# Convolution steps placed earlier, tap products behind their step, and four weight remainders on GpSimd

## What was changed

Three things are moved. In the first block's list, `conv_mean` and `conv_centre` come before and after the last `cgate` unit, `conv_var` and `conv_scale` after the second unit of `out1b`, `conv_gate` after its fourth, and `conv_cast` after the second unit of `g0`; the weight conversions inside `conv_scale` are dropped. The tap products of a step with two units are issued after the step's work, no longer between its two conversions. In the second mixer the remainders of units 8 to 11 are computed by GpSimd and no longer by VectorE, and ScalarE's square root (`conv_sd`) comes after the last copy of the probabilities (`probs`, 3).

```diff
@@ -133,20 +133,20 @@
     wide("cgate", CGATE, 1)
     pl.add("ret_out", "T", 3)
     wide("cgate", CGATE, 2)
+    pl.add("conv_mean", "T")
     wide("cgate", CGATE, 3)
+    pl.add("conv_centre", "T")
     wide("out1b", 0, 0, "w_ret_out", 1024)
-    pl.add("conv_mean", "T")
     wide("out1b", 0, 1, "w_ret_out", 1024)
-    pl.add("conv_centre", "T")
+    pl.add("conv_var", "T")
+    pl.add("conv_scale", "T")
     wide("out1b", 0, 2, "w_ret_out", 1024)
-    pl.add("conv_var", "T")
     wide("out1b", 0, 3, "w_ret_out", 1024)
-    pl.add("conv_scale", "T")
+    pl.add("conv_gate", "T")
     wide("g0", GL, 0)
     wide("g0", GL, 1)
-    pl.add("conv_gate", "T")
+    pl.add("conv_cast", "T")
     wide("g0", GL, 2)
-    pl.add("conv_cast", "T")
     wide("g0", GL, 3)
     wide("out0", 0, 0, "w_conv_out")
     wide("out0", 0, 1, "w_conv_out")
@@ -630,7 +630,6 @@
                     elif name == "conv_scale":
                         act.wait_ge(S["small_read"], small["conv"] + 2)
                         nc.scalar.activation(rtw, rtw, ACT.Sqrt).then_inc(S["conv_sd"], 1)
-                        heads(by[("g0", 0)]["u"] + 2)
                         act.wait_ge(S["conv_u"], 1)
                         nc.scalar.activation(tmpx8, cy[:, :, :], ACT.Tanh, scale=0.5).then_inc(S["conv_t"], 1)
                     elif name == "conv_gate":
@@ -798,13 +797,6 @@
                 u_tap0, u_tap1 = by[("glu_b", 1)]["u"], by[("conv_mean", 0)]["u"]
                 u_attn0, u_attn1 = by[("attn_start", 0)]["u"], by[("attn_act", 0)]["u"]
                 tap_share = [0.4 if u_attn0 <= u < u_attn1 else 1.0 for u in range(u_tap0, u_tap1)]
-
-                def due_taps(s):
-
-                    if u_tap0 <= s["u"] < u_tap1:
-                        known = 2 * TAPS * (s["j"] + 1 if s["name"] == "glu_a" else s["j"] if s["name"] == "glu_b" else 4)
-                        taps(min(known, int(taps_total * sum(tap_share[:s["u"] + s["nu"] - u_tap0]) / sum(tap_share))))
-
                 bc8 = lambda ap: ap.rearrange("p (o n) -> p o n", o=1).to_broadcast([P, KT, T])
 
                 def rotate_heads(x, t, heads_):
@@ -825,9 +817,6 @@
                 for s in steps:
                     name, j, n = s["name"], s["j"], s["n"]
                     if s["nu"]:
-                        rests(s["u"] + 2)
-                        if s["nu"] == 2:
-                            due_taps(s)
                         rests(s["u"] + s["nu"] + 1)
                         if name not in ("g0", "g1", "g2"):
                             dve.wait_ge(G["unit_done"], g0 + s["u"] + s["nu"])
@@ -923,7 +912,6 @@
                         dve.wait_ge(S["conv_sd"], 1)
                         own.link(V.reciprocal(rtw, rtw))
                         own.link(V.tensor_tensor(cy[:, :, :], cy[:, :, :], bc8(rtw), ALU.mult))
-                        rests(by[("g0", 0)]["u"] + 2)
                         for ft in range(KT):
                             ins = V.tensor_scalar(cy[:, ft, :], cy[:, ft, :], par["ln_g"][:, ft:ft + 1], par["ln_b"][:, ft:ft + 1], ALU.mult, ALU.add)
                             ins.then_inc(S["conv_u"], 1) if ft == KT - 1 else own.step(ins)
@@ -1019,8 +1007,9 @@
                         for t in range(NT):
                             x = Xr[:, t, j * CH:(j + 1) * CH]
                             V.tensor_tensor(x, A[t], x, ALU.add).then_inc(S["x_done"], 1)
-                    if s["nu"] == 1:
-                        due_taps(s)
+                    if s["nu"] and u_tap0 <= s["u"] < u_tap1:
+                        known = 2 * TAPS * (j + 1 if name == "glu_a" else j if name == "glu_b" else 4)
+                        taps(min(known, int(taps_total * sum(tap_share[:s["u"] + s["nu"] - u_tap0]) / sum(tap_share))))
         clear(nc, S)
 
 
@@ -1156,12 +1145,13 @@
 
 
 ACT2 = [("q", 0), ("kvsu", 0), ("g1", 0), ("sv", 0), ("exps", 0), ("probs", 0), ("exps", 1), ("cb", 0), ("probs", 1), ("exps", 2),
-        ("sgu", 0), ("probs", 2), ("exps", 3), ("conv_sd", 0), ("probs", 3), ("y_attn", 0), ("conv_hi", 0), ("sgu_t", 0), ("attn_t", 0), ("out", 0), ("out", 1)]
+        ("sgu", 0), ("probs", 2), ("exps", 3), ("probs", 3), ("conv_sd", 0), ("y_attn", 0), ("conv_hi", 0), ("sgu_t", 0), ("attn_t", 0), ("out", 0), ("out", 1)]
 HI2 = {("q", 0): 3, ("kvsu", 0): 5, ("g1", 0): 6, ("exps", 0): 8, ("probs", 0): 9, ("probs", 1): 10, ("attn_t", 0): 11}
 DVE2 = [("q", 0), ("kvsu", 0), ("tq", 0), ("sv", 0), ("tk", 0), ("ch", 0), ("masked", 0), ("cc", 0), ("masked", 1), ("taps", 0), ("cb", 0),
         ("values", 0), ("masked", 2), ("sgu", 0), ("values", 1), ("masked", 3), ("conv_mean", 0), ("values", 2), ("sgu_n", 0), ("conv_n", 0),
         ("values", 3), ("conv_lo", 0), ("sgu_t", 0), ("attn_n", 0), ("attn_t", 0), ("out", 0), ("out", 1)]
-LO2 = {("q", 0): 3, ("kvsu", 0): 5, ("sv", 0): 6, ("ch", 0): 7, ("conv_n", 0): 9, ("attn_t", 0): 10, ("out", 0): 11}
+LO2 = {("q", 0): 3, ("kvsu", 0): 5, ("sv", 0): 6, ("ch", 0): 7}
+POOL2 = range(8, 12)
 PLAN2, SRC2 = plan_second()
 U2 = PLAN2.units
 P2 = dict(b_ada=48, norm1_g=8, norm2_g=8, gain=8, conv_w=6, sgu_b=4, qg=64, kg=64, sink=8)
@@ -1595,10 +1585,18 @@
                          w, 1.0 / 64, S["a_rstd"])
                 pool.wait_ge(S["g_ss"], 1)
                 rstd(GRS, GSS, 8, 1.0 / 64, S["g_rstd"])
-                pool.wait_ge(S["y_sq"], 2)
-                rstd(YRS[:, 2:4], YSS[:, 2:4], 2, 1.0 / 256, S["y_rstd"])
-                pool.wait_ge(S["y_sq"], 4)
-                rstd(YRS[:, 0:2], YSS[:, 0:2], 2, 1.0 / 512, S["y_rstd"])
+                for u in POOL2:
+                    if u == 11:
+                        pool.wait_ge(S["y_sq"], 4)
+                        rstd(YRS[:, 0:2], YSS[:, 0:2], 2, 1.0 / 512, S["y_rstd"])
+                    g = g0 + u
+                    pool.wait_ge(G["lo_ready"], g)
+                    pool.wait_ge(G["hi_ready"], g + 1)
+                    nc.gpsimd.tensor_tensor(w_lo[:, g % NRAW, :], raw[:, g % NRAW, :], w_hi[:, g % NW, :].bitcast(F32),
+                                            ALU.subtract).then_inc(G["lo_ready"], 1)
+                    if u == 9:
+                        pool.wait_ge(S["y_sq"], 2)
+                        rstd(YRS[:, 2:4], YSS[:, 2:4], 2, 1.0 / 256, S["y_rstd"])
                 norm_early(nc, pool, env)
 
             @block.vector
@@ -1794,6 +1792,7 @@
                             V.tensor_tensor(w, A[t], g1[:, c], ALU.mult).then_inc(S["acc_read"], 1)
                             dve.wait_ge(S["acc_read"], n_out[j] + t + 1)
                             V.tensor_tensor(Xr[:, t, c], Xr[:, t, c], w, ALU.add).then_inc(S["x_done"], 1)
+        env["rests"][0] = g0 + U2
         clear(nc, S)
 
 
```

## The computation

```python
def conv_module(u_glu, gate, dw, db, ln_g, ln_b):
    a, b = jnp.split(u_glu, 2, axis=-1)
    v = a * jax.nn.sigmoid(b)
    y = conv(v, dw) + db                      # depthwise over the sequence, 31 taps
    mu = jnp.mean(y, axis=-1, keepdims=True)
    var = jnp.mean(jnp.square(y - mu), axis=-1, keepdims=True)
    y = (y - mu) * lax.rsqrt(var + EPS) * ln_g + ln_b
    return jax.nn.silu(y) * jax.nn.silu(gate)

# first block, each layer
y_conv = conv_module(...) @ w_conv_out
merged = g[0] * y_conv + g[1] * y_ret + g[2] * y_attn
x = x + merged @ w_out

# second block, each layer: the mixer
h = rms_norm(x) * (1 + sc1) + sh1
q, k, v, cb, cc, ch, su, sv = split(h @ w_in)
y_attn = sliding_window_attention(q, k, v, ...)
y_conv = cb * short_conv(cc * ch)             # 3 taps
y_sgu = chunked_spatial_gating(su, sv, ...)
merged = concat([rms_norm(y_attn), rms_norm(y_conv), rms_norm(y_sgu)])
x = x + g1 * (merged @ w_out)
```

## The kernel as it stood

| what | value |
|---|---|
| time, median of 3 runs | 3160.13 us (3158.51 to 3162.59) |
| profiled execution: its own time, its span | 3160.13 us, 3157.9 us |
| mean granted TensorE clock | 0.97 of full speed |
| TensorE matmuls busy | 2945.2 us (93%) |
| VectorE busy | 2303.7 us (73%) |
| ScalarE busy | 1484.3 us (47%) |
| GpSimd busy | 427.0 us (14%) |
| weight remainder on VectorE (L739), 128x2048 | x158, mean 2289 ns |
| weight upper part on ScalarE (L565), 128x2048 | x158, mean 1912 ns |
| VectorE busy in the stretch 400 to 480 us | 78.55 of 80 us |

### Its profile

How to read it: one execution, slowest core, us unless ns; L and a number is a source line. 1 busy time by engine, 2 the same in 40 slices (tenths; PEclk the granted TensorE clock), 3 DMA queues, 4 the chain that set the end, 5 groups by cost and what they waited for, 6 DMA issues and landing times. The chain is left out here.

```text
span 3157.9 us, 48895 instructions
## 1 busy us (share of the span) xinstructions
PE 2945.2 (93%) x19366; PEld 2694.8 (85%) x19366; DVE 2303.7 (73%) x4101; ACT 1484.3 (47%) x2301; POOL 427.0 (14%) x250
## 2 busy tenths in 40 slices
PE   6899998999999898999899999998799879999998
PEld 5798887888888787999789988887699879988887
DVE  4858996686899766793976677777599496556665
ACT  3354433434433344445654455554454574445554
POOL 0100000010000000697000000001189500000000
PEclk8999999999999999999999999999899999999999
DMA  6435554543455452555136677773245414555554
GB/s 196 162 127 187 201 200 148 191 172 130 177 200 200 165 183 86 172 183 174 41 141 233 221 246 246 272 269 125 101 162 183 133 46 161 185 180 193 193 193 160
DMA packets 125974, 547.95 MB, mean 174 GB/s; under 512 B 13715, under 2 KB 17972, under 8 KB 101300
## 3 DMA queue, kind: packets, MB, share of 16 engines
q1 hardware_dynamic: 125604, 544.30, 50.2%
q10 hardware_dynamic: 144, 0.52, 0.0%
HBM read 538.48 MB, written 6.29 MB: 173 GB/s over the span
## 5 line engine op out<-in xcount | busy, mean ns | idle before, releaser
L1979 PE MATMUL e_ps<-k_hhi,q_hi 128*128 128x256 f32 x2304 | 657.4, 285 | 0.1
L1979 PE MATMUL e_ps<-k_hlo,q_hi 128*128 128x256 f32 x2304 | 653.1, 283 | 0.0
L1979 PE MATMUL e_ps<-k_hhi,q_lo 128*128 128x256 f32 x2304 | 653.0, 283 | 0.0
L2259 DVE TENSOR_TENSOR q_lo<-q_raw,q_hi 128x1024 fp32r<-128x1024 f32 x394 | 483.0, 1226 | 184.1 <-ACT q_hi L2068 183.1
L2068 ACT ACTIVATE q_hi<-q_raw 128x1024 fp32r<-128x1024 f32 x538 | 564.8, 1050 | 4.0 <-DMA q_raw<-up 2.8
L739 DVE TENSOR_TENSOR k_wlo<-k_raw,k_whi 128x2048 fp32r<-128x2048 f32 x158 | 361.1, 2289 | 149.2 <-ACT k_whi L565 149.1
L1979 PEld LDWEIGHTS e_ps<-k_hhi,q_hi 128*128 128x128 f32 x2304 | 444.0, 193 | 0.6 <-DVE k_hlo L2286 0.5
L1979 PEld LDWEIGHTS e_ps<-k_hlo,q_hi 128*128 128x128 f32 x2304 | 443.8, 193 | 0.0
L1979 PEld LDWEIGHTS e_ps<-k_hhi,q_lo 128*128 128x128 f32 x2304 | 443.3, 192 | 0.0
L565 ACT ACTIVATE k_whi<-k_raw 128x2048 fp32r<-128x2048 f32 x158 | 301.3, 1912 | 240.5 <-PE f_psA L423 93.2
L1960 POOL TENSOR_TENSOR q_lo<-q_raw,q_hi 128x1024 fp32r<-128x1024 f32 x144 | 370.8, 2588 | 79.4 <-ACT q_hi L2068 79.0
(11 more groups left out here) (351 smaller groups left out, 5398.2 us busy)
## 6 DMA issues: line engine op xcount, KB each, us to landing
k_raw<-ws SPq DMA_DIRECT2D x180, 1024.0 KB, 4.8
q_raw<-down SPq DMA_DIRECT2D x288, 512.0 KB, 3.5
q_raw<-up SPq DMA_DIRECT2D x256, 512.0 KB, 3.6
k_x<-ada SPq DMA_DIRECT2D x48, 512.0 KB, 3.7
e_ada<-ada SPq DMA_DIRECT2D x48, 512.0 KB, 5.2
out<-k_x SPq DMA_DIRECT2D x3, 1024.0 KB, 4.3
k_x<-out SPq DMA_DIRECT2D x3, 1024.0 KB, 6.9
k_x<-x SPq DMA_DIRECT2D x2, 1024.0 KB, 5.9
```

Source lines behind the costliest of these rows:

```text
L1979: last = nc.tensor.matmul(psD(n), w, h, start=kt == 0 and i == 0, stop=kt == KT - 1 and i == 2)
L2259: V.tensor_tensor(lo[:, i % RING, :], raw[:, i % RING, :], hi[:, i % RING, :].bitcast(F32), ALU.subtract).then_inc(S["lo_dve"], 1)
```

## A guess before measuring

TensorE was taken to set the pace, stopping only where a VectorE and ScalarE chain comes late. Gains of 0.6 + 2 + 0.8 us, doubled, about 7 us, gave 3153 us, range 3138 to 3163.

## On the chip

Run time went up by 1.1%.

The changed kernel takes 3195.56 us (median of 4 runs, 3193.82 to 3198.13) against 3159.32 us for the kernel before. The ratio is 1.0112, 95% interval [1.0093, 1.0131]: slower, by 36 us. Over all 29 of its runs the changed kernel has a median of 3194.8 us (3182.5 to 3202.4), so a difference of a few us between two kernels is not clear by the times alone. The profiled execution took 3199.72 us with a span of 3197.9 us.

What follows compares the result with a forecast made beforehand.

Steps and rivals of the forecast that it cites:

- The end of the convolution chain: End of each first-block layer: the 8.0 us wait goes, new weight waits come, 0.6 us won per layer.
- the second new wait: TensorE's wait at the third unit of g0, behind the gate's cast, forecast near 5.4 us.
- The taps behind each two-unit step: Earlier in each first-block layer: moved taps shorten waits for weights, perhaps 2 us.
- The weight remainders on GpSimd: Second mixer: two weights leave VectorE ahead of the reciprocal; 0.7 to 0.8 us of the 5.0 us wait goes.
- The clock: Whole kernel: clock losses were to stay about equal.
- strongest way to a slower kernel: First-block layers: taps over two fewer units and new weight waits add 3 us per layer, 3164 us; slower had 0.13.

## Looking back

### Why the prediction was wrong

The prediction was about 7 us less time; measured were 36 us more, 3195.6 against 3159.3 us. The main cause is the place of the tap products. With them put back between the two weight conversions the changed kernel took 3173.4 us, 22 us less. The second cause is the work given to GpSimd: with all remainders on VectorE and the square root in its old place the kernel took 3180.3 us, 15 us less. The reordered convolution steps alone took 3157.8 us, ratio 0.9996, no difference.

- **The end of the convolution chain** (its steps placed sooner, a weight conversion taken out) was forecast as 0.6 us won per layer: the 8.0 us wait goes, waits near 3.7 and 5.4 us for weights come, and the wait for the taps stays near 5.6 us. This step held in its mechanism. Alone, the new order had a wait of 5.6 us for the taps and two for weights, 6.8 us together and 3.5 us at most. The chain without the conversion took 9.6 us where 9.5 us had been forecast. Only the second new wait was sized too large. TensorE's idle time fell by 0.6 us per layer, but that the sum came out is partly luck: what the second wait lacked was made up by short waits elsewhere that were not in the forecast.

- **The taps behind each two-unit step** were forecast to win 2 us per layer, since the weight conversions come sooner. This is the step that failed, in its sign. TensorE's waits for weight remainders in those steps did not get shorter but grew, from 4.6 to 9.6 us in the second layer. The forecast priced the shorter way to the weights and not what VectorE does while TensorE computes. Before, the taps of a step ran after the first conversion, while TensorE was still at work on the step's units. Now VectorE converts both units, idles until TensorE's product and ScalarE's tanh of it are there, does the step's work, and then runs 3.6 to 4.0 us of taps ahead of the next step's conversions. At the first attention scores this reads as nine taps of 3.64 us ahead of the masking, which comes 6.0 us later than before. The debt moves on and is not tied to one place. With the taps put back in the attention's gate steps alone the kernel took 3193.3 us, no clear gain. With all five steps ahead of the attention put back it took 3186.6 us, with the eight later ones 3179.6 us. The second layer went from 559.6 to 566.6 us, nearly all of it idle time of TensorE (42.3 against 35.7 us): the waits for remainders grew by 5.0 us, and the wait for the taps ahead of the mean went from 5.2 to 8.1 us.

- **The weight remainders on GpSimd** were forecast to win 0.7 to 0.8 us per mixer, because GpSimd had time to spare. GpSimd did have the time: its subtractions take 4.5 to 4.7 us, forecast were about 5. The Sqrt did become what the reciprocal waits for (4.6 us), but TensorE's wait stayed at 5.1 us against 5.0, so the gain did not come. What was missed is that the subtractions hold VectorE. While one ran, a 128x4 operation of VectorE with both inputs in SBUF took 4.55 us in place of 0.17, and ended when GpSimd's did; four tap products of 128x256 took 6.01 in place of 1.66 us. The three holds add up to about 12.6 us per mixer (4.4, 4.35 and 3.9), on the chain of mask, exponential and transpose that TensorE follows: ScalarE's exponential behind the third hold waited 4.5 us for it, before 0.6. The conversions taken from VectorE had mostly filled its slack. The mixers went from 112.8 and 112.5 to 121.3 us each, of which 5.4 and 5.6 us are idle time of TensorE and about 3 us a lower clock. Two runs show that it is the holding. The kernel before with three products on GpSimd that nobody waits for had the same instructions held (3.58 us beside a product of 3.60 us), mixers longer by 3.8 and 5.2 us, and 3.7 and 3.4 us more idle time. The changed kernel with each subtraction in four pieces had a hold of 1.27 us where it had been 4.55, mixers longer by 3.8 and 4.3 us, and only 1.1 and 2.2 us more idle time. That leaves little more than these 1 to 2 us per mixer for the order of the square root and for what waits for GpSimd.

  This agrees with the Trainium skill, "SBUF — State Buffer", section "Who interferes with whom": a VectorE instruction with two SBUF inputs contends with a GpSimd instruction that reads SBUF, the port pair that they share is an exclusive lock, and the order of issue decides which of them blocks the other. The trace agrees to within 0.03 us at the ends. The page also states that a VectorE instruction with at most one SBUF input, outside its two-port modes, does not contend. The trace agrees there too: with one input in PSUM, VectorE's row at 1274.10 us ran undisturbed beside a GpSimd subtraction.

- **The clock** was forecast as "about equal". It was not. TensorE's matmuls were busy 2961.2 us in place of 2945.2, at a mean granted clock of 0.965 in place of 0.970: 16 of the 40 us by which the profiled span grew. About 7 us of them lie in the first layer (533.5 against 526.8 us) and 3 us in each mixer (clock 0.87 against 0.89 and 0.90). In the first layer the clock was 0.50 for 5 us behind a stop of 4.8 us. The second layer had 6.6 us more idle time and no such loss (busy 524.3 against 523.9 us), so more idle time alone does not decide it. The size is uncertain, since the first layer of identical code was busy 528.1 to 533.5 us.

- **The range** of 3138 to 3163 us left out the forecast's own strongest way to a slower kernel, which was put at 3164 us, from two fewer units for the taps and the new weight waits. Neither of them shows: with the order alone changed, the layers had their old length. The slowdown came mainly by two ways that the forecast had not priced, a place on an in-order engine and a hold between two engines.

What stays open is the split of the taps' 22 us over the places of the first layer; in the second, the five steps ahead of the attention gave back 3.0 us of idle time and the eight later ones 4.5, of 7.2. In the first layer loads have a part. With the taps moved, ScalarE waits 37.5 us for loaded weights between 90 and 480 us, against 10.6 us before, and the modulation's load, issued from the same queue, waits 80.8 in place of 62.3 us for VectorE. This follows from the taps of the later steps: with those eight put back the two waits are 22.5 and 65.7 us, with the five ahead of the attention put back they stay at 39.9 and 85.5 us. One such wait of 7.4 us lies ahead of the stop of 4.8 us at 271 us. How much of the first layer's loss the loads make up was not tried apart.

### What to carry to other kernels

On an engine that works in order, filler work belongs where the engine would wait for another one anyway. Read from the timeline what it does in that wait before the work is moved behind it, since the debt passes to the next step. Split each stage into busy and idle time of the engine that sets the pace, and read the granted clock beside it: a stop can cost a second time, by the clock behind it. Before work is moved to GpSimd, look at which VectorE instructions fall in its time: those with both inputs in SBUF stood still here until the GpSimd instruction ended, even one of 128x4 elements, and short GpSimd instructions limit one hold.

### What the runs showed of the hardware that had not been expected

- A VectorE operation of 128x4 elements was held for 4.55 us by a GpSimd subtraction of 4.58 us that began 0.04 us sooner. Split into four of 128x512, GpSimd took 5.03 us instead, and the same operation 1.27 us.
- A GpSimd product of 128x2048 with both inputs the same tile and a plain float32 output took 3.60 to 3.77 us; the subtraction of two different tiles with a rounded output took 4.50 to 4.74 us. Which of the two differences counts was not tried.
